# A feed-forward of seven block products throughout, in two phases through DRAM

## The chip, the cores and the metric

The kernel runs on one core of one Trainium2 chip. The metric is the device time of one execution in microseconds. The core has TensorE (PE: matmuls; PEld: its weight loads), VectorE (DVE), ScalarE (ACT) and GpSimd (POOL), and a queue SP from which this kernel starts its transfers.

## The reference, cut to what matters

A decoder of two layers takes 1024 prompt rows and 32 sample rows of width 1024, 1056 rows in all, in fp32. Each layer mixes tokens, adds the result to x, and then runs a feed-forward block of inner width 2816, which is what changes here:

```python
h = rmsnorm(x, gain)
gate, up = split(h @ w_ffn_in, 2)     # 1024 -> 2 x 2816
x = x + (silu(gate) * up) @ w_ffn_out # 2816 -> 1024
```

Outputs are both groups' rows and the new states of the mixers; none of the mixers' code changes.

## The kernel before, in words

All rows of x stay in SBUF as nine tiles (eight of 128 rows, one of the 32 sample rows). An fp32 operand of a product is split into a high part, which ScalarE copies to the rounded format fp32r, and a low part, the difference, which GpSimd or VectorE subtracts. A product is three passes: high x high, low x high, high x low.

The norm ahead of a feed-forward (`norms`) walks over the tiles: TensorE multiplies the last output group of the mixer, VectorE adds it into x, ScalarE squares and scales the row, TensorE transposes it (L1792), VectorE applies the gain, ScalarE makes the high part, GpSimd the low part (L1082).

`ffn(L)` then walks over 22 chunks of 128 inner features. A chunk is 72 matmuls of 352 columns for the gate and 72 for the up features (`feat_mm`, L1690): three groups of rows by eight k by three passes. ScalarE applies SiLU, VectorE multiplies (`gated`). Two chunks make a pair. The product of a pair's features with the output weight (256 features) is made for the 1024 prompt rows as seven block products for eight: sums of blocks of `gated` (VectorE: `x_pair_sum`) meet sums of blocks of the weight (GpSimd: `w_pair_sum`, L1096). Its groups of three matmuls of 512 columns (`pair_group`, L1744, L1745, L1751) stand between the matmuls of the next pair, nine of which lie from one group to the next, and VectorE adds each result straight into x (L1177). The last pair is multiplied plainly at the end (`outs`, L1728, L1772): in layer 0 inside the norm of layer 1, in layer 1 with nothing after it but the stores.

The order on each engine is written out in the program; engines meet by semaphores. A call such as `wait(pe, uV, c, "m2")` waits for a named step of a chunk. SP issues all loads in the order of the code.

## Time and profile before

| what | us |
|---|---|
| median of 3 runs (lowest, highest) | 2836.83 (2836.31, 2838.09) |
| span of the profiled execution | 2839.4 |
| busy in it: PE, PEld | 2671.9, 2415.4 |
| busy in it: DVE, POOL, ACT | 1585.9, 853.9, 815.6 |
| feed-forward of layer 0, first product to last pair's | 764.3 to 1492.1 |
| feed-forward of layer 1, the same | 2078.9 to 2804.2 |

The profile is of one execution; its span runs from its first instruction to its last and stands for that execution's own time. Busy times of different engines overlap. TensorE's loads of weights (PEld) run beside its matmuls. In rows of the profile "L1690" is line 1690 of the kernel before; "<-" between names reads "written from", and "<-" inside brackets names what ended an idle time.

### The profile page before, as it was taken

Reading aid. Unit: us, or ns where it says so; the run is one execution under the profiler, and the core shown is the slowest. Engines: PE = TensorE matmul, PEld = TensorE weight load, DVE = VectorE, ACT = ScalarE, POOL = GpSimd, SP = SyncE. Lnnn points to the kernel's source line nnn. Section 1 sums busy time; section 2 is a strip of 40 time slices with the busy share of each in tenths; the row PEclk is TensorE's granted clock in tenths of the full one; section 3 lists DMA queues with packets and bytes.
Section 4 is the critical chain, followed back from the end, with each engine's and each line's share of the span. In section 5 each row is a group of like instructions: output and inputs, shape, how many; then the busy total and the mean of one; then the engine's idle time right before and its main releaser. Section 6 shows DMA issues by size and latency. Waiting matters only on the chain.

```text
span 2839.4 us, 42638 instructions
## 1 busy us (share of the span) xinstructions
PE 2671.9 (94%) x15984; PEld 2415.4 (85%) x15984; DVE 1585.9 (56%) x2698; ACT 815.6 (29%) x1450; POOL 853.9 (30%) x522
## 2 busy tenths in 40 slices
PE   5889999999799999999998888888899999999998
PEld 5669999998699999999996767767599999999997
DVE  4343544444446666666664353565536666666665
ACT  4431122122522222222216342444542222222220
POOL 5003332233433333333324100110143333333330
PEclk9899999999899999999998899999899999999999
DMA  4221011110211211111110231101111111121111
GB/s 133 66 60 54 22 48 54 39 46 8 68 45 45 54 49 44 44 44 44 44 53 23 67 87 26 23 23 42 31 45 45 44 44 52 52 54 48 44 30 62
DMA packets 186036, 135.47 MB, mean 48 GB/s; under 512 B 19617, under 2 KB 175457, under 8 KB 185889
## 3 DMA queue, kind: packets, MB, share of 16 engines
q1 hardware_dynamic: 181760, 129.69, 16.5%
q10 hardware_dynamic: 4160, 4.19, 0.5%
q8 instruction: 79, 1.29, 0.2%
q14 instruction: 37, 0.30, 0.0%
HBM read 124.61 MB, written 11.27 MB: 48 GB/s over the span
## 4 chain that ended last, share of the span: by engine, by line
PE 86%; ACT 4%; DVE 4%; PEld 2%; issue 2%; POOL 1%; DMA 0%; SPq 0%; PEldq 0%; ACTq 0%; DVEq 0%
PE ps L1690 50%; PE ps L1751 14%; PE ps L1728 8%; PE ps L2043 3%; PE ps L1886 1%; PE ps L1897 1%; PE ps L1916 1%; POOL w_lo L634 1%; ACT normed L658 1%; PEld ps L1717 1%; PEld ps L1690 1%; ACT w_hi L630 1%; PE ps L1744 1%; PE ps L1745 1%; PE ps L1930 1%
## 5 line engine op out<-in xcount | busy, mean ns | idle before, releaser
L1177 DVE TENSOR_TENSOR x<-x,ps 128x512 f32<-128x512 f32 (+1 forms) x1086 | 706.1, 684 | 423.0 <-PE ps L1751 370.9
L1690 PE MATMUL ps<-hT_hi,w_hi 128*128 128x352 f32 x2976 | 679.9, 331 | 20.2 <-POOL w_lo L634 19.6
L1690 PE MATMUL ps<-hT_lo,w_hi 128*128 128x352 f32 x2976 | 672.5, 328 | 0.0
L634 POOL TENSOR_TENSOR w_lo<-w_raw,w_hi 128x1024 fp32r<-128x1024 f32 x150 | 366.6, 2460 | 1007.9 <-ACT w_hi L630 835.6
L1690 PE MATMUL ps<-hT_hi,w_lo 128*128 128x352 f32 x2976 | 667.7, 327 | 0.1
L1690 PEld LDWEIGHTS ps<-hT_hi,w_lo 128*128 128x128 f32 x2976 | 533.0, 191 | 58.5 <-issue 1.6
L1690 PEld LDWEIGHTS ps<-hT_hi,w_hi 128*128 128x128 f32 x2976 | 515.2, 192 | 24.8 <-issue 13.8
L1690 PEld LDWEIGHTS ps<-hT_lo,w_hi 128*128 128x128 f32 x2976 | 517.0, 191 | 5.4 <-issue 3.9
L1751 PE MATMUL ps<-w_pair_hi,m_hi_lo 128*128 128x512 f32 x1120 | 350.0, 394 | 0.0
L1102 POOL TENSOR_TENSOR w_pair_lo<-w_pair_sum,w_pair_hi 128x512 fp32r<-128x512 f32 x100 | 128.4, 1292 | 435.6 <-ACT w_pair_hi L658 435.6
L1728 PE MATMUL ps<-w_hi,m_hi_lo 128*128 128x512 f32 (+1 forms) x688 | 229.9, 416 | 18.4 <-POOL w_lo L634 8.6
L658 ACT ACTIVATE m_hi_lo<-x_pair_sum 128x512 fp32r<-128x512 f32 x100 | 62.6, 632 | 554.2 <-PE ps L1751 322.0
L1751 PE MATMUL ps<-w_pair_lo,m_hi_lo 128*128 128x512 f32 x560 | 219.8, 392 | 0.0
L1751 PEld LDWEIGHTS ps<-w_pair_hi,m_hi_lo 128*128 128x128 f32 x1120 | 195.3, 188 | 0.0
L1728 PEld LDWEIGHTS ps<-w_hi,m_hi_lo 128*128 128x128 f32 (+1 forms) x688 | 118.5, 186 | 59.2 <-DVE x L1180 19.5
L1102 POOL TENSOR_TENSOR w_pair_lo<-w_pair_raw,w_pair_hi 128x512 fp32r<-128x512 f32 x40 | 50.9, 1295 | 311.7 <-ACT w_pair_hi L658 311.7
L1728 PE MATMUL ps<-w_lo,m_hi_lo 128*128 128x512 f32 (+1 forms) x344 | 139.2, 405 | 0.0
L1096 POOL TENSOR_TENSOR w_pair_sum<-w_pair_raw 128x512 f32<-128x512 f32 x100 | 126.8, 1295 | 0.0
L1751 PEld LDWEIGHTS ps<-w_pair_lo,m_hi_lo 128*128 128x128 f32 x560 | 105.0, 188 | 24.6
L846 ACT ACTIVATE w_hi<-w_raw 128x1024 fp32r<-128x1024 f32 x88 | 88.1, 1048 | 110.5 <-DVE gated L1177 110.0
L1180 DVE SCALAR_TENSOR_TENSOR x<-ps,hg_row_rstd,x 128x512 f32<-128x512 f32 (+1 forms) x108 | 79.1, 749 | 62.7 <-issue 33.5
L658 ACT ACTIVATE gated<-ps 128x1056 f32<-128x1056 f32 x44 | 46.5, 1056 | 219.7 <-PE ps L1690 219.7
(251 smaller groups left out, 3003.7 us busy)
## 6 DMA issues: line engine op xcount, KB each, us to landing
w_raw<-in_w_ffn_in_dram SPq DMA_DIRECT2D x176, 256.0 KB, 3.1
w_pair_raw<-in_w_ffn_out_dram SPq DMA_DIRECT2D x88, 256.0 KB, 4.3
w_raw<-in_w_in_hgrn_dram SPq DMA_DIRECT2D x52, 256.0 KB, 4.7
w_raw<-in_w_out_dram SPq DMA_DIRECT2D x32, 256.0 KB, 4.0
w_raw<-in_w_in_swa_dram SPq DMA_DIRECT2D x24, 256.0 KB, 3.9
x<-in_x_prompt_dram SPq DMA_DIRECT2D x8, 512.0 KB, 10.0
w_raw<-in_w_mem_kv_dram SPq DMA_DIRECT2D x16, 256.0 KB, 6.5
cache<-in_cache_mem_k_dram SPq DMA_DIRECT2D x4, 1024.0 KB, 7.2
```

The costliest lines, as they stand in the source:

```text
L630: nc.scalar.activation(slot(0, s), raw[:, raw_slot(j), :], ACT.Copy).then_inc(w_hi, 1)
L634: nc.gpsimd.tensor_tensor(slot(1, s), raw[:, z, :], slot(0, s).bitcast(F32), ALU.subtract).then_inc(w_lo, 1)
L658: nc.scalar.activation(out, in_, fn, **kw).then_inc(steps.sem, 1)
L846: nc.scalar.activation(slot(0, (ODD if odd else EVEN)[z]), raw[:, z, :], ACT.Copy).then_inc(w_hi, 1)
L1096: nc.gpsimd.tensor_tensor(ysum[:, Y_BUF[p], :], y_block(*a), y_block(*b), ALU.add if sign > 0 else ALU.subtract).then_inc(yP.sem, 1)
L1102: nc.gpsimd.tensor_tensor(ycomb[1][:, RING[p], :], y_source(p), ycomb[0][:, RING[p], :].bitcast(F32), ALU.subtract).then_inc(yP.sem, 1)
L1177: return V_.tensor_tensor(out, a, b, op)
L1180: return V_.scalar_tensor_tensor(out=out, in0=a, scalar=s, in1=b, op0=op0, op1=op1)
L1690: return mmul(ps[:, b0 + g, 0:TW], slot(a, s)[:, P * k:P * k + P], hT[b][:, k, TW * g:TW * g + TW], start=m < 3, stop=m >= 69)
L1728: ins = mmul(ps[0:rows(i), b0 + n, :], m_rows(b, p, i), slot(a, s)[:, 512 * n:512 * n + 512], start=q == 0, stop=q == len(steps) - 1)
L1751: ins = mmul(ps[:, b, :], xcomb[v][RING[p]][:, P * j:P * j + P], ycomb[a][:, RING[p], :], start=q == 0, stop=q == 2)
L2043: ins = mmul(ps[:, 6 + l % 2, 64 * i:64 * i + 64].rearrange("p (b w) -> p b w", w=w), K[:, P * i:P * i + P], qv, start=True, stop=True)
```

## The change

The feed-forward is cut into two phases.

Phase one makes all gated features. The 1056 rows are two halves of 528, and gate and up weights of a chunk with the two halves of k make a block matrix of two by two. A chunk (`window`) is seven block products (`product`) of 4 k by 3 passes by 2 groups of 264 columns, whose sums of row blocks (T1 to T4) are built once per layer in a norm of its own (`up_norm`, tiles in the order `ORD`), and whose sums of weight blocks (S1 to S4) GpSimd makes for each chunk. The first chunk takes its products in the order `UP_FIRST`; its weight sums are made in `first_sums`, called after the sample rows' tile. The gated rows of each chunk are stored to DRAM (`spill`). The sample rows' output is two plain fp32 matmuls a chunk (`sample_down`), which gather in one bank over all chunks.

Phase two multiplies the 1024 gated prompt rows with the output weight, again as seven block products, each over 11 of the 22 chunks: 77 slots of 12 matmuls of 512 columns, in the order `DOWN`. For each slot SP loads blocks of gated rows and of the weight, VectorE makes the sum and low part of the row block, GpSimd those of the weight block, ScalarE both high parts, into rings of four. Only the seven products' ends are added into x. The norm of layer 1 waits for these adds, and y is stored in two halves of four tiles.

The diff, cut; the constants come first, then SP, ScalarE, GpSimd, VectorE and TensorE:

```diff
+HC = 528
+HS0 = 512
+HS1 = TS // 2
+KH = KT // 2
+NK = NCH // 2
+ORD = [0, 1, 2, 3, 8, 4, 5, 6, 7]
+S_POS = ORD.index(8)
+UP_W = ["A11", "S2", "A12", "S3", "S1", "A22", "S4"]
+UP_X = ["B11", "T2", "B21", "T3", "T1", "T4", "B22"]
+UP_BANK = [4, 0, 4, 0, 2, 4, 2]
+UP_START = [True, True, False, False, True, True, False]
+UP_RING = [0, 1, 2, 3, 0, 1, 2]
+UP_FIRST = [0, 2, 1, 3, 4, 5, 6]
 X_OF = [((0, 1), -1, (0, 0)), ((0, 0), 0, None), ((0, 0), 1, (1, 0)), ((0, 1), 1, (1, 1)),
         ((1, 1), 0, None), ((0, 0), 1, (1, 1)), ((1, 0), -1, (1, 1))]
 Y_OF = [((0, 0), 1, (0, 1)), ((0, 1), -1, (1, 1)), ((1, 1), 0, None), ((0, 0), 0, None),
         ((1, 0), -1, (0, 0)), ((0, 0), 1, (1, 1)), ((1, 0), 1, (1, 1))]
 ADD_TO = [[(1, 1, 1)], [(0, 1, 1), (1, 1, 1)], [(0, 0, -1), (0, 1, 1)], [(1, 0, 1), (1, 1, -1)],
           [(0, 0, 1), (1, 0, 1)], [(0, 0, 1), (1, 1, 1)], [(0, 0, 1)]]
+DOWN = [2, 1, 6, 5, 4, 3, 0]
+NSLOT = 7 * NK
+BANKS = [(4, 5, 0, 1), (2, 3, 6, 7)]
...
+                def spill(c):
+                    for h in range(2):
+                        sp.dma_start(rows_out[P * c:P * c + P, 512 * h:512 * h + 512],
+                                     gated[:, h, HS1 * h:HS1 * h + HS0]).then_inc(spilled, 16)
+                def window(c, e, first=False, loads=True):
+                    if not first:
+                        wait(sp, uV, c + (N - 1), "m2")
+                        spill(c - 1)
+                        wait(sp, uS, c + (N - 1), "o")
+                        down_load(c)
+                    if loads:
+                        wait(sp, wL, c + N, "l5")
+                        for b in range(4):
+                            block_load(c + 2, e, b)
...
+                def x_load(a, h, k):
+                    sp.dma_start(xblk[a, h][k][:, :], rows_out[P * (NK * a + k):P * (NK * a + k) + P, 512 * h:512 * h + 512]
+                                 ).then_inc(x_block_in[a, h][k], 16)
...
+            for half in range(2):
+                sp.wait_ge(down_added, DOWN_ADDED[7] + DOWN_ADDED[7 if half else 5])
+                for i in range(4 * half, 4 * half + 4):
+                    sp.dma_start(y_prompt[0, i * P:(i + 1) * P, :], x[:, i, :]).then_inc(stored_y, 16)
...
+                        elif t == NPT:
+                            act.wait_ge(sample_added, 3)
                         else:
-                            act.wait_ge(x_added, first * OUTG + 2 * t + 2)
+                            act.wait_ge(down_added, DOWN_ADDED[7])
...
+            def up_norm(L, r0, middle):
...
+                        for o in ("B22", "T2", "T3", "T1"):
+                            ins = sub_(top[o][1][:, :, c:c + n], stage[o, 1][:, :, c:c + n],
+                                       top[o][0][:, :, c:c + n].bitcast(F32))
+                    ins.then_inc(nP.sem, 1)
+                    if i == NPT:
+                        middle()
+                wait(pool, zA, L, "t4")
+                sub_(top["T4"][1], stage["T4", 1], top["T4"][0].bitcast(F32)).then_inc(zP.sem, 1)
...
-                def products(t, n):
-                    los(n, (2, 3))
-                    split(2 * t + 1, True)
-                    wait(pool, yP, n, "l1")
-                    sums(n, (5, 6))
-                    los(n, (4, 5, 6))
...
+                def window(c, e, n, last=False):
+                    w_lo_of(c, e, 4)
+                    w_lo_of(c, e, 5)
+                    if not last:
+                        blocks(1 - e, n, (2, 3))
+                        wait(pool, wL, c, "l4")
+                        w_sum(c + 1, 1 - e, 1)
+                    w_lo_of(c, e, 6)
+                    if not last:
+                        blocks(1 - e, n, (0, 1))
+                        w_sum(c + 1, 1 - e, 2)
+                        w_sum(c + 1, 1 - e, 3)
+                        wait(pool, wL, c, "l6")
+                        w_sum(c + 1, 1 - e, 4)
+                        for q in range(4):
+                            w_lo_of(c + 1, 1 - e, q)
+                def first_sums():
+                    pool.wait_ge(out_ready, OUTG * FOUT0[L])
+                    blocks(0, NK * L + 1, range(4))
+                    for k in (1, 2, 3, 4):
+                        w_sum(N, 0, k)
...
+                def y_sum(s):
+                    u, k, *_, ya, sign, yb = down_sources(s)
+                    if not sign:
+                        return
+                    y_ready(pool, L, s)
+                    pool.wait_ge(dP, NSLOT * L + s - 3)
+                    nc.gpsimd.tensor_tensor(ring_raw[w_ring_slot(s)][:, :], y_of(s, ya)[:, :], y_of(s, yb)[:, :],
+                                            ALU.add if sign > 0 else ALU.subtract).then_inc(dY, 1)
+                def y_lo(s):
+                    u, k, *_, ya, sign, yb = down_sources(s)
+                    r = w_ring_slot(s)
+                    pool.wait_ge(dYA, NSLOT * L + s + 1)
+                    src = ring_raw[r] if sign else y_of(s, ya)
+                    sub_(ring[1][r][:, :], src[:, :], ring[0][r][:, :].bitcast(F32)).then_inc(dYL, 1)
+                for s in range(NSLOT):
+                    if s + 1 < NSLOT:
+                        y_sum(s + 1)
+                    y_lo(s)
...
+                def sums(p):
...
+                    wait(dve, nG, r, "g1")
+                    tt(at_("T1", 1), at_("T1", 0), at_("T3", 0), ALU.subtract).then_inc(zV.sem, 1)
+                    wait(dve, zV, a, "t1")
+                    tt(at_("T2", 1), at_("B22", 1), at_("T1", 1), ALU.subtract).then_inc(zV.sem, 1)
+                    wait(dve, zV, a, "t2")
+                    tt(at_("T4", 1), at_("T2", 1), at_("T3", 1), ALU.subtract).then_inc(zV.sem, 1)
+                    wait(dve, nP, r0 + (0 if i == NPT else i - 3), "lo")
+                    tt(at_("T3", 1), at_("B22", 1), at_("T1", 0), ALU.subtract).then_inc(zV.sem, 1)
...
-                def add(n, k):
...
-                        tt(dst, dst, src, ALU.add if sign > 0 else ALU.subtract).then_inc(pair_added, 1)
...
+                def window(c, first=False, between=lambda k: None):
+                    wait(dve, uP, c, "p2" if first else "p1")
+                    wait(dve, uA, c, "c1")
+                    if not first:
+                        wait(dve, uV, c - 1, "m2")
+                    tt(U2, Y, P1S, ALU.add).then_inc(uV.sem, 1)
+                    wait(dve, uP, c, "p3")
+                    tt(U3, Y, P1S, ALU.add).then_inc(uV.sem, 1)
+                    wait(dve, uP, c, "p4")
+                    wait(dve, uV, c, "s4")
+                    tt(C22, Z, U3, ALU.add).then_inc(uV.sem, 1)
+                    between(0)
+                    wait(dve, uP, c, "p5")
+                    tt(U3, U3, X, ALU.subtract).then_inc(uV.sem, 1)
+                    wait(dve, uA, c, "g1")
+                    wait(dve, uV, c, "c21")
...
+                    tt(gated[:, 0, :], flat(GA), flat(U3)).then_inc(uV.sem, 1)
+                    wait(dve, uP, c, "p6")
+                    tt(U2, Z, U2, ALU.add).then_inc(uV.sem, 1)
+                    wait(dve, uA, c, "g2")
+                    tt(gated[:, 1, :], flat(U2), flat(C22)).then_inc(uV.sem, 1)
...
+                def x_sum(s):
...
+                    tt(xring_raw[s % 4][:, :], xblk[xa][k][:, :], xblk[xb][k][:, :],
+                       ALU.add if sign > 0 else ALU.subtract).then_inc(dX, 1)
+                def x_lo(s):
...
+                    tt(xring[1][s % 4][:, :], src[:, :], xring[0][s % 4][:, :].bitcast(F32), ALU.subtract).then_inc(dXL, 1)
...
+                            dst = x[:, 4 * h + j, 512 * n:512 * n + 512]
+                            tt(dst, dst, ps[:, BANKS[u % 2][j], :], ALU.add if sign > 0 else ALU.subtract
+                               ).then_inc(down_added, 1)
...
-            def pair_group(n, k, L):
...
-                def chunk(c, odd, between):
...
-                    for m in range(144):
...
-                        ins = feat_mm(g, 0, m) if m < 72 else feat_mm(u, 3, m - 72)
...
+                def product(c, q, first=False, done=None):
+                    if q == 0 and not first:
+                        wait(pe, uV, c - 1, "c21")
+                        wait(pe, uA, c - 1, "g1")
+                    if q == 1 and not first:
+                        wait(pe, uV, c - 1, "s4")
+                    if q == 2:
+                        wait(pe, uA, c, "c1")
+                    if q == 3:
+                        wait(pe, uV, c, "s2")
...
+                    wait(pe, wL, c, f"l{UP_FIRST.index(q) if first else q}")
...
+                    for k in range(KH):
+                        for v, (a, b) in enumerate(PASS):
+                            for g in range(2):
+                                ins = mmul(ps[:, b0 + g, 0:HC // 2], ring[a][r][:, P * k:P * k + P],
+                                           xo[b][:, k, HC // 2 * g:HC // 2 * g + HC // 2],
+                                           start=UP_START[q] and k + v == 0, stop=k == KH - 1 and v == 2,
+                                           skip_group_check=True)
+                    ins.then_inc(uP.sem, 1)
+                def sample_down(c, start=False, stop=False):
+                    wait(pe, uV, c, "m2")
+                    pe.wait_ge(down_loaded, 16 * c + 16)
+                    for n in range(2):
+                        ins = mmul(ps[TS * n:TS * n + TS, 6, :], gated.rearrange("p h t -> p (h t)")[:, HS0:HS0 + TS], wdown[:, 512 * n:512 * n + 512],
+                                   start=start, stop=stop, skip_group_check=True)
+                    ins.then_inc(uS.sem, 1)
+                def window(c, start=False):
+                    for q in range(7):
+                        product(c, q)
+                        if q == 1:
+                            sample_down(c - 1, start)
...
+                for q in UP_FIRST:
+                    if q == 0:
+                        wait(pe, nP, r0 + S_POS, "lo")
+                    if q == 1:
+                        wait(pe, nP, r0 + NT - 1, "lo")
+                        wait(pe, nG, r0 + NT - 1, "g1")
+                    if q == 5:
+                        wait(pe, zP, L, "t4")
+                    product(N, q, first=True)
...
+                    pe.wait_ge(dXL, NSLOT * L + s + 1)
+                    pe.wait_ge(dYL, NSLOT * L + s + 1)
+                    for j in range(4):
+                        for v, (a, b) in enumerate(PASS):
+                            ins = mmul(ps[:, BANKS[u % 2][j], :], xring[b][s % 4][:, P * j:P * j + P],
+                                       ring[a][w_ring_slot(s)][:, :], start=k == 0 and v == 0, stop=k == NK - 1 and v == 2)
+                    ins.then_inc(dP, 1)
...
-                last_out = dict(o=FOUT0[L], j=None, srcs=[(0, EVEN[0]), (1, EVEN[1])], ready=last_ready(L))
-            outs(**last_out)
```

## Rows read from the trace of the kernel before

**Rows 1.** Windows: stretch, us, busy PE PEld DVE ACT POOL, PEclk, DMA share, GB/s.

```profile
813.80:1492.10 678.30, 678.30 (x3801) 633.36 (x3800) 457.70 (x670) 144.25 (x217) 244.87 (x155) 1.00 0.18 47
764.30:813.80 49.50, 49.50 (x291) 49.46 (x290) 5.58 (x7) 9.79 (x12) 19.62 (x12) 0.94 0.24 65
1492.10:1559.60 67.50, 53.63 (x296) 43.87 (x294) 31.88 (x57) 44.41 (x62) 31.02 (x14) 0.89 0.09 24
2804.20:2839.40 35.20, 27.66 (x108) 20.52 (x107) 16.86 (x24) 1.08 (x1) 0.00 (x0) 0.89 0.31 123
10.00:20.00 10.00, 6.97 (x31) 6.21 (x32) 8.18 (x16) 7.46 (x15) 4.33 (x2) 1.00 1.05 370
```

**Rows 2.** Chain of waits, 2100 to 2840: its summary by line and one piece.

```profile
by line: PE ps L1690 66.2%; PE ps L1751 26.2%; PE ps L1728 3.2%; PE ps L1744 1.3%; PE ps L1745 1.3%; DVE x L1177 0.5%; PE ps L1772 0.4%; DVE gated L1177 0.2%; DVE m_hi_lo L1177 0.2%; ACT m_hi_lo L658 0.1%; DVE x_sample_sum L1573 0.1%; issue
...
2191.69 4.38 PE ps L1690 x27
```

**Rows 3.** Order of time of TensorE: start, us, line, out<-in, weights, columns, count.

```profile
922.85 0.62 PE L1751 MATMUL ps<-w_pair_hi,m_hi_lo 128*128 128x512 f32 x2
...
925.00 0.63 PE L1751 MATMUL ps<-w_pair_hi,m_hi_lo 128*128 128x512 f32 x2
```

**Rows 4.** Order of time of TensorE, 1722.6 to 1724: first and last of ten.

```profile
1722.68 0.28 PE L1717 MATMUL ps<-w_hi,hT_lo 128*128 128x256 f32 x1
...
1723.74 0.28 PE L1717 MATMUL ps<-w_hi,hT_lo 128*128 128x256 f32 x1
```

**Rows 5.** Order of time of TensorE, 174 to 177: plain fp32 matmuls, then the next.

```profile
174.59 1.93 PE L1976 MATMUL ps<-cache,sample_probT 128*32 128x256 f32 x32
176.46 0.75 PE L1690 MATMUL ps<-hT_lo,w_hi 128*128 128x352 f32 x3
```

**Rows 6.** Order of time of TensorE at 58: one plain fp32 matmul (two records).

```profile
58.12 1.13 PE L1835 MATMUL ps<-k_mem_squares,consts 128*128 128x512 f32 x2 [2.31 <-DVE v_mem L1242]
```

**Rows 7.** Order of time of GpSimd, 1027 to 1064.

```profile
1027.47 5.21 POOL L634 TENSOR_TENSOR w_lo<-w_raw,w_hi 128x1024 fp32r<-128x1024 f32 x2
...
1054.54 4.78 POOL L634 TENSOR_TENSOR w_lo<-w_raw,w_hi 128x1024 fp32r<-128x1024 f32 x2 [4.69 <-ACT w_hi L846]
...
1059.29 3.79 POOL L1096 TENSOR_TENSOR w_pair_sum<-w_pair_raw 128x512 f32<-128x512 f32 x3
```

**Rows 8.** Order of time of VectorE, 758 and 1026 to 1031.

```profile
758.07 1.39 DVE L1180 SCALAR_TENSOR_TENSOR x<-ps,hg_row_rstd,x 32x512 f32<-32x512 f32 x2
...
1026.27 1.29 DVE L1177 TENSOR_TENSOR m_sample_hi_lo<-m_sample_sum,m_sample_hi_lo 128x32 fp32r<-128x32 f32 x1
...
1028.08 2.34 DVE L1177 TENSOR_TENSOR m_hi_lo<-gated,m_hi_lo 128x512 fp32r<-128x512 f32 x1
```

**Rows 9.** Order of time of GpSimd at the end of the norm in layer 0.

```profile
762.33 5.39 POOL L1082 TENSOR_TENSOR hT_lo<-normed_gained,hT_hi 128x1024 fp32r<-128x1024 f32 x3 [0.99 <-ACT hT_hi L658]
```

**Rows 10.** Order of time of TensorE: first feed-forward product of layer 0.

```profile
764.34 0.66 PE L1690 MATMUL ps<-hT_hi,w_hi 128*128 128x352 f32 x1
```

**Rows 11.** Order of time of TensorE: first feed-forward product of layer 1.

```profile
2078.90 0.43 PE L1690 MATMUL ps<-hT_hi,w_hi 128*128 128x352 f32 x1
```

**Rows 12.** ScalarE and TensorE: first norm of layer 0, first product after it.

```profile
7.17 1.06 ACT L658 ACTIVATE normed<-mem_rows 128x1024 f32<-128x1024 f32 x1 [1.41 <-DMA mem_rows<-in_mem_prompt_dram]
...
63.76 0.66 PE L1690 MATMUL ps<-hT_hi,w_hi 128*128 128x352 f32 x1 [3.91 <-POOL w_lo L634]
```

**Rows 13.** DMA issues: out<-in, queue, count, KB each, median us from issue to landing.

```profile
w_raw<-in_w_ffn_in_dram SPq DMA_DIRECT2D x176, 256.0 KB, 3.1
...
out_y_prompt_dram<-x SPq DMA_DIRECT2D x8, 512.0 KB, 2.6
```

**Rows 14.** Lines by form: busy us, mean ns of one | idle before, released by.

```profile
L1177 DVE TENSOR_TENSOR x<-x,ps 128x512 f32<-128x512 f32 x1072 | 696.7, 684 | 418.2 <-PE ps L1751 370.9 <-PE ps L1728 42.3 <-PE ps L1772 4.8
...
L1177 DVE TENSOR_TENSOR x_pair_sum<-gated 128x512 f32<-128x512 f32 x100 | 67.1, 688 | 4.8
...
L658 ACT ACTIVATE m_hi_lo<-x_pair_sum 128x512 fp32r<-128x512 f32 x100 | 62.6, 632 | 554.2 <-PE ps L1751 322.0 <-DVE x_pair_sum L1177 232.2
```

More of the change, by code:

```diff
@@ new lines, in _ @@
+                j = max(j for j in range(MIX0[L], FFN0[L]) if raw_slot(j) == 2)
+                sp.wait_ge(w_hi, j + 1)
+                sp.wait_ge(w_lo, j + 1)
+                block_load(1, 1, 0)
+                block_load(1, 1, 1)
+                sp.wait_ge(out_ready, OUTG * FOUT0[L])
+                block_load(1, 1, 2)
+                block_load(1, 1, 3)
+                down_load(0)
+                window(0, 0, first=True)
+                for c in range(1, NCH):
+                    window(c, c % 2, loads=c < NCH - 2)
@@ new lines, in y_stream_load @@
+                def y_stream_load(s, a, n, k):
+                    i = stream_count(s)
+                    if i >= NSTR:
+                        back = max(v for v in range(NSLOT) if stream_count(v) == i - NSTR
+                                   and stream_count(v + 1) > i - NSTR)
+                        sp.wait_ge(dY, YSUMS[NSLOT] * L + YSUMS[back + 1])
+                    sp.dma_start(ystr[i % NSTR][:, :], y_rows(a, n, k)).then_inc(y_stream_in[i % NSTR], 16)
+                sp.wait_ge(spilled, 32 * (last))
@@ new lines, in _ @@
+                wait(sp, wL, last, "l5")
+                for k in range(NK):
+                    if k == 0:
+                        wait(sp, uP, last, "p0")
+                    x_load(0, 0, k) if k < 8 else None
+                    if k == 0:
+                        wait(sp, uP, last, "p1")
+                    x_load(1, 0, k) if k < 8 else None
+                    if k == 6:
+                        wait(sp, uP, last, "p2")
+                    if k == 8:
+                        wait(sp, uP, last, "p3")
+                        wait(sp, uV, last, "m2")
+                        spill(NCH - 1)
+                        x_load(0, 0, k)
+                        x_load(1, 0, k)
+                    if k == 9:
+                        x_load(0, 0, k)
+                        x_load(1, 0, k)
+                    if k == 10:
+                        x_load(0, 0, k)
+                        sp.wait_ge(spilled, 32 * (last + 1))
+                        x_load(1, 0, k)
+                    y_keep_load(1, 1, k)
@@ L697, in norms @@
                         norm_hi(r0 + i - 2, dst, c0, m)
-                    if i < len(srcs) and first is not None:
+                    if i < len(srcs) and second:
                         src, m, dst, c0 = srcs[i]
@@ L1208, in norms @@
                     t = i - 2 if mem else i
-                    if o is not None and 0 <= t < NT:
-                        for n in range(2):
-                            add_group(o * OUTG + 2 * t + n, t, n, scaled)
                     if i >= 2:
@@ L2177, in ffn @@
[L2177 to L2194 removed]
+                N = NCH * L
```

839 lines of the change are left out of this document (439 added, 400 removed).

## The prediction

> **What bounds the kernel now.** I read five views, in this order. The table of windows comes first [rows 1]: inside layer 0's feed-forward loop TensorE is busy for all of 678.3 us of 678.3 at a granted clock of 1.00 (2.4 GHz), while VectorE has 458 us of work, ScalarE 144 and GpSimd 245. So the loops are bound by the number and length of matmuls and by nothing else. The reader should also see the stretches that touch them: the first two chunks (49.5 us), the border to layer 1 (67.5 us, TensorE busy 53.6) and the tail (35.2 us). Second, the chain of waits over layer 1's feed-forward [rows 2] is TensorE in the gate/up line, the pair products and the last outputs; other engines hold some 2%. So work moved between the other engines is free until one of them needs longer than TensorE. Third, TensorE's order of time gives the prices. 27 gate/up matmuls of 352 columns take 4.38 us [rows 2], 0.162 each. From one pair group to the next are 2.15 us [rows 3], of which nine at 0.162 are 1.46, so 512 columns cost 0.230. Nine starts of 256 columns span 1.06 us [rows 4], 0.118 each. Fourth are GpSimd and VectorE side by side [rows 7, 8], which decides the case. Last come the first products after the norms, the border and the transfers [rows 9 to 13], and the mean durations by line [rows 14].
>
> **Up phase, per chunk.** Removed: 144 matmuls of 352 columns. Added: 7 products of 24 matmuls, 168 of 264 columns. The trace has no 264; between 256 and 352 the price rises by (0.162 - 0.118)/96 per column, so 0.118 + 8 x 0.00046 = 0.1217, and 168 x 0.1217 = 20.4 us. Bounds: 0.118 (19.8 us) and 0.123 (20.7).
> The sample rows' output is now two plain fp32 matmuls of 512 columns a chunk, in two groups of 32 rows. 16 such matmuls of 256 columns (two records each), over four such groups, held TensorE from 174.59 to 176.46 [rows 5]; that is four at once at 0.47 per 256 columns, so a pair of 512 that runs side by side is 0.95. One after the other, at the 1.13 of the fp32 matmul of 512 columns [rows 6], a pair is 2.3. The former has the same weight width, so I take 0.95: a window is 21.4 us.
> GpSimd has 7 low parts and 4 block sums of 512 a window, 11 x 1.26 = 13.9 us (three such operations took 3.79 [rows 7]); ScalarE 7 copies at 0.63 [rows 14] and three of 528; VectorE 7 of 528. All fit under 21.4. A bank is handed from one product to another with at least one product of 24 x 0.122 = 2.9 us between; the evacuation behind it (0.7 on VectorE, up to 1.3 more where it waits for GpSimd) fits. If not, a loss of 1 us a window is 44 in all, the bound that I keep. On SP's queue the blocks of a chunk are asked for two windows (43 us) ahead, against 3.1 us to land [rows 13]; the spill and the row of the output weight have a window. I cost these at nothing.
>
> **Down phase, per layer.** Removed: the pair products between the up matmuls, the last outputs and most of the 1072 adds into x [rows 14] (48 a layer now, off TensorE's path). Added: 77 slots of 12 matmuls of 512 columns, 77 x 12 x 0.230 = 212.5 us. Each slot needs fresh operands: GpSimd a sum of weight blocks and a low part, VectorE a sum of row blocks and a low part, ScalarE two copies (1.3 us). GpSimd alone, 2.5 us, would stay under the slot's 2.76. But VectorE's two operations read both inputs from SBUF. In the trace such an operation does not run beside GpSimd's: one of 32 elements took 1.29 us and one of 512 took 2.34 while GpSimd was busy [rows 8], against 0.69 [rows 14], and the two GpSimd operations around the latter took 5.21 instead of 4.78 [rows 7]. Operations of VectorE with an input in PSUM show no such wait. So a VectorE operation of 512 takes 0.43 to 0.5 away from GpSimd; I take 0.5.
> Slots by kind: products 0, 5 and 6 have both sums (33 slots): 2.5 + 2 x 0.5 = 3.5. Products 1 and 4 have the weight sum alone (22): 3.0. Products 2 and 3 have no weight sum (22): TensorE's 2.76. In all 115.5 + 66.0 + 60.7 and 1 for the turn between phases: 243 us. Bounds: TensorE alone, 216.5 (with 4 for the turn, which nothing then hides), and the lock for VectorE's whole 0.69, 33 x 3.88 + 22 x 3.19 + 60.7 = 259, with the turn 260.
> The row says that GpSimd lost 0.43 for one operation. The Trainium skill, in "SBUF — State Buffer", section "Who interferes with whom", makes the shared ports of VectorE and GpSimd an exclusive lock, taken against a VectorE operation with two SBUF inputs; in "SBUF: two separate sides" it is held for the whole instruction. By the row the phase is 243 us, by the whole instruction 260; that rule is a rival below.
> Blocks in flight: at most 121 of 256 KB in 243 us, 130 GB/s; from 10 to 20 us the queue moved 370 [rows 1]. Hidden.
>
> **The norm ahead of it.** First products start at 764.34 and 2078.90 [rows 10, 11]. Product 1, the third of the changed kernel's first window, waits for the whole chain on GpSimd, which starts near 759.5, when the last out group has been added (the operation at 758.07 [rows 8]): four weight sums 5.0, sixteen low parts 20.0 and T4 of 2112 columns 4.95 (two of 1024 are 4.78 [rows 7]), one more low part 1.25, together 31.2; sixteen VectorE sums at 0.5 of lock, 8; some 4 in which GpSimd waits for held-up sums and ScalarE's copies. It ends at 802.7, 38.4 later than before, when three low parts of 5.39 [rows 9] were left. For layer 1 I take the same. Cover: only two of the seven products can run before. Bounds 28 (no lock) and 45.
>
> **Sum per layer.** From that product on: 5 x 2.92 + 21 x 21.4 + 2.4 of cold clock (the first two chunks took 49.5 us [rows 1], 291 x 0.162 is 47.1) + 243 = 709.4. Before: 727.8 (764.3 to 1492.1) and 725.3 (2078.9 to 2804.2). Gains 18.4 and 15.9, less 38.4 twice: +20.0 and +22.5.
> **Border.** The last outputs ran inside the norm of layer 1. Before, 67.5 us [rows 1]; in layer 0, with no outputs inside, the same norm took 56.6 from its first operation to the first product [rows 12]. After: 2.6 for the last four adds (0.69 each at most [rows 14]), then 56.6, so -8 (bounds -11, and +3 if the outputs were wholly hidden in it).
> **Tail.** 35.2 before [rows 1]. After: four last adds 2.6, then 2 MB still to store: 5.7 at 370 GB/s [rows 1], 2.6 for one to land [rows 13], 1 for the end: 12, so -23 (bounds -27, and -15 at the 123 GB/s of this stretch).
> All: +20.0 + 22.5 - 8 - 23 = +11.5. The span of 2839.4 becomes 2851; the runs' median lies 2.6 below the profiled span, so 2849 us.
>
> **The rivals.** Each changes one step of the sum.
> 1. *Two engines side by side* (the other side). If the lock does not cost GpSimd throughput, the down phase is TensorE's own: -26.5 a layer, and the norm -10.6: 2849 - 74 = 2775. For: VectorE's sums ran at 0.69 in the mean [rows 14]. Against: the held-up operations [rows 7, 8]. It wins once GpSimd's slot falls under 2.76 us; 2837 is reached at a mean slot of 3.08, against 3.16 here.
> 2. *The lock for the whole instruction*: +17 a layer, 2883.
> 3. *Sample matmuls one after the other*: 44 x 1.35 = +59, 2908. For: they stand alone between fp32r products. Against: the four groups at once [rows 5].
> 4. *A hand-over of banks shows*, 1 us a window: +44, 2893. For: a VectorE operation that waits for GpSimd then has an evacuation queued behind it.
> 5. *The shorter matmuls reach their column rate.* At 2.4 GHz 264 columns are 110 ns, not 122: 44 x 168 x 0.012 = -89, so 2760; 256 columns at 118 instead of 107 speak against it [rows 4]. The Trainium skill's "TensorE: Matmul & The Clock Gate", section "Back-to-back issue gap", gives N/2.4 + 2.5 ns, 112.5 for 264; the trace disagrees (109 by it for 256, 118 measured).
>
> **Chances.** The forecast, at 2825 to 2880 by itself, has 0.55; rival 1 has 0.17, rival 2 0.08, rival 3 0.07, rival 4 0.10, rival 5 0.03. 0.2% is 5.7 us, about what a measurement of this kernel can tell from no change. Faster: rivals 1 and 5 with 0.16 of the forecast, where prices come out below the middle, 0.36. Same: 0.13 of the forecast. Slower: the rest, 0.51. The range 2765 to 2895 takes in rivals 1, 2 and 4 and leaves out rivals 3 and 5 and the outer parts of the others, some 0.2.
>
> **What would show it.** Windows of 21.4 us with TensorE always busy; a down stretch near 243 us in which TensorE waits before slots of products 6, 5 and 0 for GpSimd's low parts, and not in products 2 and 3; the first window's product 1 near 803 and 38 later than before in layer 1; a tail of 12 us. I would be wrong if TensorE's idle time in the down phase also lowers its clock (0.89 in stretches with a fifth idle [rows 1]), if VectorE and not GpSimd is the late one, or if the windows have gaps.

## The result and the profile after

The changed kernel took 2844.02 us (median of 11 runs, 2839.99 to 2850.89) against 2836.31 for the kernel before in the same sessions (11 runs, 2829.9 to 2840.56): ratio 1.0031, 95% interval 1.0021 to 1.0041. It is slower by about 9 us; 2849 was forecast. The profiled span is 2842.2 us.

TensorE's busy time fell from 2671.9 to 2577.8 us. So the change did take 94 us of matmuls away, and waiting took them back. The table of windows of the changed kernel (columns as in [rows 1]) shows where: the norm of layer 0 from the first out group to product 1, seventeen chunks of the up phase, the down phase of layer 0, the border, the down phase of layer 1 and the tail.

```profile
723.60:795.90 72.30, 35.88 (x174) 28.52 (x174) 46.14 (x69) 40.66 (x73) 50.21 (x39) 0.74 0.05 15
839.20:1206.80 367.60, 367.60 (x2927) 350.90 (x2926) 108.48 (x119) 101.29 (x170) 245.59 (x187) 1.00 0.31 97
1266.30:1505.80 239.50, 227.02 (x928) 170.57 (x928) 203.18 (x178) 88.89 (x151) 208.58 (x130) 1.00 0.39 128
1505.80:1564.70 58.90, 32.10 (x187) 28.34 (x186) 18.20 (x37) 42.84 (x61) 30.60 (x14) 0.69 0.09 28
2592.50:2832.50 240.00, 226.76 (x928) 170.64 (x928) 202.25 (x178) 88.90 (x151) 207.34 (x130) 1.00 0.38 127
2832.50:2842.20 9.70, 0.13 (x1) 0.00 (x0) 2.48 (x4) 0.00 (x0) 0.00 (x0) 0.67 0.54 216
```

In the up phase TensorE is busy for all of the stretch at a granted clock of 1.00, as in the loop before [rows 1]. In the norm it is busy for half of 72.3 us, and in the down phases for 227 of 240, with GpSimd at 207 to 209 and VectorE at 202 to 203 beside it.

The chain of waits of the changed kernel over chunks of the up phase (start, us, what) gives the price of a window: 168 matmuls of 264 columns in 20.64 us, 0.1229 each, and the sample rows' pair (four records) in 0.98.

```profile
818.68 20.64 PE ps L2405 x168
839.32 0.98 PE ps L2416 x4
840.30 20.64 PE ps L2405 x168
```

The down phase is seen best with three engines in order of time, here in product 6, whose slots need both sums: GpSimd, then VectorE, then TensorE's first matmul of a slot.

```profile
1340.89 1.82 POOL L1262 TENSOR_TENSOR w_ring_l<-w_ring_sum,w_ring_h 128x512 fp32r<-128x512 f32 x1
1342.67 1.75 POOL L1354 TENSOR_TENSOR w_ring_sum<-y_stream,y_keep 128x512 f32<-128x512 f32 x1
1344.38 1.83 POOL L1262 TENSOR_TENSOR w_ring_l<-w_ring_sum,w_ring_h 128x512 fp32r<-128x512 f32 x1
1346.17 1.75 POOL L1354 TENSOR_TENSOR w_ring_sum<-y_stream,y_keep 128x512 f32<-128x512 f32 x1
```

```profile
1340.89 0.68 DVE L1408 TENSOR_TENSOR x_ring_sum<-x,x 128x512 f32<-128x512 f32 x1
1341.50 1.77 DVE L1408 TENSOR_TENSOR x_ring_l<-x_ring_sum,x_ring_h 128x512 fp32r<-128x512 f32 x1
1343.19 1.27 DVE L1408 TENSOR_TENSOR x<-x,ps 128x512 f32<-128x512 f32 x2
1344.39 0.68 DVE L1408 TENSOR_TENSOR x_ring_sum<-x,x 128x512 f32<-128x512 f32 x1
1344.99 1.77 DVE L1408 TENSOR_TENSOR x_ring_l<-x_ring_sum,x_ring_h 128x512 fp32r<-128x512 f32 x1
```

```profile
1342.86 0.47 PE L2461 MATMUL ps<-w_ring_h,x_ring_h 128*128 128x512 f32 x1 [0.45 <-POOL w_ring_l L1262]
...
1346.35 0.47 PE L2461 MATMUL ps<-w_ring_h,x_ring_h 128*128 128x512 f32 x1 [0.44 <-POOL w_ring_l L1262]
```

From one slot to the next are 3.49 us (3.40 in most other slots of products 6 and 5). GpSimd has two operations in them and never rests: they start 1.78 and 1.71 us apart, where 1.25 is their length alone [rows 7]. VectorE's low part is in flight for 1.77 us, of which 1.1 is a wait for GpSimd's operation; the adds into x, with one input in PSUM, take 1.27 for two, as before. TensorE waits 0.45 us a slot for the weight's low part.

TensorE's order of time from the first out group to product 1 shows the norm. The first fence is layer 0 of the kernel before and the same row of its layer 1, the second the changed kernel's layer 0.

```profile
729.92 1.19 PE L1728 MATMUL ps<-w_hi,m_hi_lo 128*128 128x512 f32 x2 [0.54 <-issue]
...
2041.58 0.73 PE L1772 MATMUL ps<-w_hi,m_hi_lo 128*128 128x512 f32 x2 [0.94 <-DVE m_hi_lo L1177]
```

```profile
723.60 1.19 PE L2002 MATMUL ps<-w_hi,m_hi_lo 128*128 128x512 f32 x2 [0.54 <-issue]
...
788.33 0.81 PE L2405 MATMUL ps<-up_B_0dt.float32r,w_ring_h 128*128 128x264 f32 x2 [9.79 <-ACT up_p L792]
...
795.94 0.48 PE L2405 MATMUL ps<-up_T_0dt.float32r,w_ring_h 128*128 128x264 f32 x2 [3.13 <-POOL w_ring_l L1262]
```

Before, 34.4 us lie between that out group and the first product of the feed-forward [rows 10]; now 72.3 to product 1, 37.9 more. (The mixer ahead ended 6.3 us earlier in this execution than in the profiled one of the kernel before; between executions of one stretch of unchanged code this place moved by up to 8.5 us, so the stretches are compared from their own start.) Product 2, the one that starts at 788.33, waited for ScalarE's copy `up_p`, queued behind the whole norm there.

The chain of waits of the changed kernel for the last tile of this norm: the first and the last of VectorE's four sums, GpSimd's low parts (the fourth of the four in one row is T4's), and the low part of a weight block.

```profile
775.93 1.72 DVE up_T_1dt.float L1408
...
781.11 1.58 DVE up_T_1dt.float L1408
...
786.25 8.33 POOL up_T_1dt.float32r L1262 x4
794.57 1.23 POOL w_ring_l L1262
```

### The profile page after: what moved, and what is told of

Read it like the earlier page. It is cut to its first block, busy times and chain, and to the rows that moved or that the text cites. A ratio compares the mean times of both kernels' runs of the same rounds, so it can differ in the third digit from the quotient of the medians.

```text
span 2842.2 us, 43725 instructions
## 1 busy us (share of the span) xinstructions
PE 2577.8 (91%) x17008; PEld 2268.3 (80%) x17008; DVE 1362.9 (48%) x2020; ACT 961.6 (34%) x1782; POOL 1421.1 (50%) x982
## 4 chain that ended last, share of the span: by engine, by line
PE 72%; POOL 10%; DVE 6%; ACT 5%; issue 3%; PEld 2%; DMA 0%; SPq 0%; PEldq 0%; DVEq 0%; ACTq 0%; POOLq 0%
PE ps L2405 31%; PE ps L1964 14%; PE ps L2461 6%; PE ps L2002 6%; POOL w_ring_sum L1354 4%; POOL w_ring_l L1262 4%; PE ps L2288 3%; DVE up_T_1dt.float L1408 2%; PE ps L2416 2%; PE ps L2131 1%; PE ps L2142 1%; PE ps L2161 1%; POOL w_lo L768 1%; ACT normed_rows L792 1%; PEld ps L1991 1%
## 5 line engine op out<-in xcount | busy, mean ns | idle before, releaser
L1262 POOL TENSOR_TENSOR w_ring_l<-w_sum,w_ring_h 128x512 fp32r<-128x512 f32 x176 | 245.8, 1397 | 177.8 <-ACT w_ring_h L1034 177.8
L2405 PE MATMUL ps<-up_T_0dt.float32r,w_ring_h 128*128 128x264 f32 x1408 | 288.0, 286 | 7.6 <-POOL w_ring_l L1262 6.0
L2405 PE MATMUL ps<-up_T_1dt.float32r,w_ring_h 128*128 128x264 f32 x1408 | 286.7, 285 | 0.0
L2405 PE MATMUL ps<-up_T_0dt.float32r,w_ring_l 128*128 128x264 f32 x1408 | 286.6, 285 | 0.0
L2461 PE MATMUL ps<-w_ring_h,x_ring_h 128*128 128x512 f32 x616 | 251.2, 408 | 26.6 <-POOL w_ring_l L1262 17.2
L2461 PE MATMUL ps<-w_ring_l,x_ring_h 128*128 128x512 f32 x616 | 244.2, 396 | 0.0
L2461 PE MATMUL ps<-w_ring_h,x_ring_l 128*128 128x512 f32 x616 | 243.8, 396 | 0.0
L1964 PE MATMUL ps<-hT_hi,w_hi 128*128 128x352 f32 x864 | 209.4, 344 | 20.2 <-POOL w_lo L768 19.6
L2405 PEld LDWEIGHTS ps<-up_T_1dt.float32r,w_ring_h 128*128 128x128 f32 x1408 | 219.0, 189 | 0.0
L1964 PE MATMUL ps<-hT_lo,w_hi 128*128 128x352 f32 x864 | 203.6, 333 | 0.0
L1964 PE MATMUL ps<-hT_hi,w_lo 128*128 128x352 f32 x864 | 199.1, 331 | 0.1
```

Source lines behind the costliest of these rows:

```text
L1262: return nc.gpsimd.tensor_tensor(out, a, b, ALU.subtract)
L1964: return mmul(ps[:, b0 + g, 0:TW], slot(a, s)[:, P * k:P * k + P], hT[b][:, k, TW * g:TW * g + TW], start=m < 3, stop=m >= 69)
L2405: ins = mmul(ps[:, b0 + g, 0:HC // 2], ring[a][r][:, P * k:P * k + P], xo[b][:, k, HC // 2 * g:HC // 2 * g + HC // 2], start=UP_START[q] a ...
L2461: ins = mmul(ps[:, BANKS[u % 2][j], :], xring[b][s % 4][:, P * j:P * j + P], ring[a][w_ring_slot(s)][:, :], start=k == 0 and v == 0, stop= ...
```

## The experiments

Times are medians; ratios are against the kernel before on the same chip. "First product", "product 6" and so on are stretches of layer 0's down phase, worked out from TensorE's order of time as the start of a product's first matmul to that of the next; 11 slots of 12 matmuls. Where a norm is the subject, "product 1" and "product 2" are those of the up phase's first window.

| kernel | product 2 | 1 | 6 | 5 | 4 | 3 | 0 | phase, us |
|---|---|---|---|---|---|---|---|---|
| changed | 34.2 | 32.0 | 37.8 | 36.5 | 32.5 | 30.9 | 35.6 | 239.4 |
| all on VectorE | 37.5 | 30.9 | 31.5 | 30.9 | 30.9 | 30.9 | 31.5 | 224.2 |
| low part on VectorE | 37.4 | 30.9 | 31.5 | 33.1 | 30.9 | 30.9 | 30.9 | 225.7 |
| no row sums | 32.4 | 30.9 | 32.3 | 32.5 | 32.4 | 30.9 | 30.9 | 222.4 |
| all on VectorE, turn mended | 32.3 | 30.9 | 31.5 | 30.9 | 30.9 | 30.9 | 31.5 | 219.0 |

**All operands of the down phase on VectorE.** GpSimd's two operations move over, with the same waits.

```diff
+                def y_sum(s):
...
+                    dve.wait_ge(dP, NSLOT * L + s - 3)
+                    tt(ring_raw[w_ring_slot(s)][:, :], y_of(s, ya)[:, :], y_of(s, yb)[:, :],
+                       ALU.add if sign > 0 else ALU.subtract).then_inc(dY, 1)
...
                         x_sum(s + 1)
+                        y_sum(s + 1)
                     x_lo(s)
+                    y_lo(s)
```

> In the down phase VectorE makes all four operand parts (sum and low part of row block and of weight block) and GpSimd none. Theory A (exclusion): a VectorE operation with two SBUF inputs costs 0.61 us when GpSimd is silent, so slots with both sums need 4 x 0.61 plus adds, about 2.9, the others TensorE's 2.76; the phase falls from 239 to about 221 us, the kernel from 2844 to about 2808. Rival B (those VectorE operations are slow by themselves, 1.4 us as in the changed kernel's mean): slots of 5 us, phase above 330, the kernel above 3000. Rival C (the operands' latency through the ring binds, not an engine's throughput): phase stays near 239.

Measured: 2817.71 us, ratio 0.993 (0.9913 to 0.9947). The slots fell to TensorE's own 2.81, so rivals B and C fall. The two rows below, lines by form of the down phase of layer 0, are the low parts of the weight and of the row block in this run; the next two are the same work in the changed kernel, there on GpSimd and VectorE.

```profile
L1403 DVE TENSOR_TENSOR w_ring_l<-w_ring_sum,w_ring_h 128x512 fp32r<-128x512 f32 x55 | 37.7, 685 | 0.0
L1403 DVE TENSOR_TENSOR x_ring_l<-x_ring_sum,x_ring_h 128x512 fp32r<-128x512 f32 x55 | 37.6, 684 | 0.0
```

```profile
L1262 POOL TENSOR_TENSOR w_ring_l<-w_ring_sum,w_ring_h 128x512 fp32r<-128x512 f32 x55 | 92.1, 1675 | 0.1
L1408 DVE TENSOR_TENSOR x_ring_l<-x_ring_sum,x_ring_h 128x512 fp32r<-128x512 f32 x55 | 79.9, 1455 | 0.1
```

VectorE's operation is no slower in itself: 684 ns with GpSimd silent, 1455 with it busy. Four of them on one engine fit a slot in which two and two on two engines did not. The kernel gained 26 us and not the 36 expected. In layer 0 the first product got 3.3 us longer (in layer 1, where the granted clock stayed at 1.00 behind its waits, it took 34.4), and in each layer TensorE waited 2.91 us ahead of the first slot, where the changed kernel waited 0.44. The run on the turn between the phases returns to that.

**Only the weight's low part on VectorE.** The lines of `y_lo` above move, those of `y_sum` stay on GpSimd.

> In the down phase only the low part of the weight block moves from GpSimd to VectorE; GpSimd keeps the sums of weight blocks. Theory A: GpSimd's one operation of 1.25 and VectorE's three at 0.43 to 0.5 exclude each other and sum to 2.55 to 2.75 a slot, just under 2.76; phase about 218 to 224, kernel about 2805. Rival B: VectorE's three at 1.4 are 4.2 a slot, phase about 300. Rival C: near 239. If GpSimd alone were late and nothing excluded anything: 217, the same as A here.

Measured: 2818.6 us, ratio 0.9937 (0.9921 to 0.9954). One operation of 1.25 and three at 0.44 to 0.5 fit 2.81, and the slots say so in all products but one: product 5 took 3.0 a slot. There VectorE and not GpSimd is the late one: GpSimd's sum starts just ahead of VectorE's row sum, which four times in a row took 1.2 or 1.8 us instead of 0.68, and TensorE waited twice, 0.46 and 0.45 us, for VectorE's low part. Why this happens in product 5 and not in product 6 is not shown.

**No row sums.** VectorE keeps its low part; the sums of row blocks are gone (every entry of `X_OF` is a single block), and ScalarE gets two waits of its own ahead of the first slots.

```diff
-X_OF = [((0, 1), -1, (0, 0)), ((0, 0), 0, None), ((0, 0), 1, (1, 0)), ((0, 1), 1, (1, 1)),
+X_OF = [((0, 1), 0, None), ((0, 0), 0, None), ((0, 0), 0, None), ((0, 1), 0, None),
...
```

> The sums of row blocks are left out (the first block is used alone, so the output is not the reference's); GpSimd's work stays as it is. Theory A: with one VectorE operation of 0.45 less, slots with both sums go from 3.3 to about 3.0, slots with the row sum alone stay at TensorE's 2.76, slots of products 1 and 4 stay near 2.93: phase about 228 to 231 instead of 239, kernel about 2825. Rival D (GpSimd is late by its own length, VectorE takes nothing from it): no change, 239 and 2844.

Measured in one run: 2812.78 us, phase 222.4. This is the run that tells exclusion from a GpSimd that is merely slow: its work is untouched, and yet its slots of products 6 and 5 fell from 3.4 and 3.3 to 2.95, those of product 4 stayed at 2.95. The windows of product 6, the changed kernel's and this run's, columns as before:

```profile
1332.50:1370.20 37.70, 33.49 (x132) 23.94 (x132) 37.70 (x31) 13.36 (x22) 37.70 (x23) 1.00 0.31 98
```

```profile
1333.20:1365.60 32.40, 32.39 (x134) 24.03 (x132) 18.64 (x20) 12.69 (x22) 32.40 (x23) 1.00 0.35 107
```

GpSimd (the last of the five busy times) fills the whole stretch in both, with 23 operations, in 37.7 us and in 32.4. One VectorE operation fewer a slot gave it 0.48 us back. The phase gained more than the expected 10, since the first product, product 1 and product 0 were shortened too.

**Half of the sample rows' output.** `for n in range(2 if start else 1)` in `sample_down`.

> Of the two plain fp32 matmuls for the sample rows only the first is issued from the second chunk on (the second half of the sample output is left out). If the pair runs side by side, a window loses nothing: 21.6 us, kernel 2844. If they run one after the other, a window loses half of the 0.98: 21.1 us, kernel about 2822.

Measured in one run: 2845.7 us. A window's chain in this run, one matmul of 512 columns (two records) instead of two:

```profile
863.53 0.98 PE ps L2416 x2
864.51 20.64 PE ps L2405 x168
```

One costs 0.98 us and two cost 0.98: they run side by side, and rival 3 falls.

**The norm's low parts on VectorE.** For tiles 4 to 7 the four low parts follow one tile later on VectorE.

```diff
+                    wait(dve, nH, r, "hi")
...
+                    for o in ("B22", "T2", "T3", "T1"):
+                        ins = tt(top[o][1][:, :, c:c + n], stage[o, 1][:, :, c:c + n],
+                                 top[o][0][:, :, c:c + n].bitcast(F32), ALU.subtract)
```

> In the norm ahead of the feed-forward the low parts of the four tiles of the second half (16 operations) move from GpSimd to VectorE; the down phase stays as changed. Theory A (VectorE's sums, each held up to 1.65 us by GpSimd's low parts, pace the norm): a tile takes VectorE 2 adds, 2 gains, 4 sums and 4 low parts at about 0.61, 7.5 us instead of 9.5, and T4's low part starts some 3 us earlier after the last tile: product 1 comes 8 to 10 us earlier in each layer, the kernel near 2826. Rival B (GpSimd's total work paces it): 20 of its 31 us go, product 1 comes 15 to 20 us earlier, the kernel near 2808. Rival C (ScalarE's order paces it): no change, 2844.

Measured: 2843.12 us, ratio 1.0027 (1.0017 to 1.0036); product 1 came 71.5 us after the first out group, against 72.3. Only rival C's number came. The chain of waits of one tile in this run shows why A failed:

```profile
771.15 1.67 ACT up_T_0dt.float32r L986 x3
772.82 0.53 ACT up_B_0dt.float32r L1003
773.37 0.69 DVE up_B_1dt.float32r L1411
774.06 1.81 DVE up_T_1dt.float32r L1411 x3
775.87 0.61 DVE up_T_1dt.float L1411
776.50 0.70 DVE up_T_1dt.float L1411
```

The sums run at 0.6 to 0.7 now, unheld, but 2.5 us of low parts stand between them on the same engine, behind ScalarE's 2.2 us of copies. A tile takes 7.6 us, and the last low part ends no earlier. B does not fit either: 20 us of GpSimd's work left the norm and nothing came of it. What VectorE won from sums no longer held it spent on the low parts. Product 1 stood within 0.1 us behind product 2 here, and that had waited 11.38 us for ScalarE's `up_p`; GpSimd's T4 and the weight's low part ended at the same time. That leaves open what paces the norm; the next run asks it.

**The norm's low parts filled with zeros.** The sixteen operations stay on GpSimd, in their place, but read nothing; the low parts are left out of the products.

```diff
+                            if i < NPT:
+                                ins = nc.gpsimd.memset(top[o][1][:, :, c:c + n].bitcast(F32), 0.0)
+                                continue
```

> The changed kernel; in the norm's second half GpSimd fills the sixteen low parts with zeros (they are left out of the products) where it subtracted: an operation that reads nothing, in the same place and order. Theory A (a row over VectorE's sums and ScalarE's copies, lengthened by the exclusion): the sums of tiles 5 to 7 run unheld at 0.7 instead of 1.65, a tile takes about 6 us instead of 6 to 9.5, and product 1 comes 6 to 10 us earlier, 62 to 66 us after the first out group instead of 72.3. Rival B (GpSimd's work in a row, as predicted): 16 to 20 us earlier, 52 to 56. Rival C (the row without the exclusion): at most 3 us earlier, the time of the last tile's low parts.

Measured in one run: 2822.69 us; product 1 came 63.9 us after the first out group. VectorE's sums of a tile in order of time, in the changed kernel and in this run, and GpSimd's filling of three parts in this run:

```profile
764.56 1.64 DVE L1408 TENSOR_TENSOR up_T_1dt.float<-up_B_1dt.float,up_T_1dt.float 128x512 f32<-128x512 f32 x1
766.23 1.64 DVE L1408 TENSOR_TENSOR up_T_1dt.float<-up_T_1dt.float,up_T_1dt.float 128x512 f32<-128x512 f32 x1
```

```profile
767.61 0.69 DVE L1411 TENSOR_TENSOR up_T_1dt.float<-up_T_1dt.float,up_T_1dt.float 128x512 f32<-128x512 f32 x1
768.41 0.69 DVE L1411 TENSOR_TENSOR up_T_1dt.float<-up_B_1dt.float,up_T_0dt.float 128x512 f32<-128x512 f32 x1
```

```profile
767.67 1.46 POOL L1278 MEMSET up_T_1dt.float32r<- 128x512 f32 x3
```

That is theory A's number. 8.4 us come from sums that are no longer held and from the last tile's own low parts; the rest of the 38 stays without any of these low parts, in the row over VectorE and ScalarE. An operation of GpSimd's that only writes and reads nothing did not hold the sums: they ran at 0.69 beside it. But the 8.4 us are what the low parts cost only as long as ScalarE's order stands. TensorE's order of time in this run has product 1 (the second row) right behind product 2, which had waited for `up_p`:

```profile
780.17 0.81 PE L2408 MATMUL ps<-up_B_0dt.float32r,w_ring_h 128*128 128x264 f32 x2 [6.24 <-ACT up_p L792]
...
785.60 0.41 PE L2408 MATMUL ps<-up_T_0dt.float32r,w_ring_h 128*128 128x264 f32 x2
```

No run joins the zeros with the order of the run "T4 later", and none shortens the row over VectorE and ScalarE: that the rest lies there is read off the chain of waits and not shown by a run.

**Both moves together, in two forms.** The edits above, with all or only the low parts of the down phase on VectorE.

> Both moves together: VectorE makes all operands of the down phase and the low parts of the norm's second half. The places lie one behind the other in time, so theory A adds them up: 2817.7 less 16 to 20, about 2800. If the gain of one were the other's, it would stay near 2817.

> The low parts alone move to VectorE, in the down phase and in the norm's second half; GpSimd keeps the sums of weight blocks. Theory A: 2818.6 less 16 to 20, about 2800, the same as with all of it moved, since both leave the down phase at TensorE's own pace.

Measured: 2813.63 us, ratio 0.9917 (0.99 to 0.9934), and 2818.31 us, ratio 0.9938 (0.9922 to 0.9955). Nothing was to be had of the norm's move here either; both expectations were off by its supposed gain.

**T4 later.** ScalarE copies the first product's bank before the last tile's high parts, T4's high part comes behind the parts of product 1 on ScalarE, its low part behind that of product 4 on GpSimd.

```diff
+                    if p == NT + 1:
+                        mid()
...
                     w_lo_of(c, e, 4)
+                    if first:
+                        wait(pool, zA, L, "t4")
+                        sub_(top["T4"][1], stage["T4", 1], top["T4"][0].bitcast(F32)).then_inc(zP.sem, 1)
```

> The changed kernel with one order: ScalarE copies the first product's bank (c1) before the last tile's high parts, and the high and low part of T4 come behind the parts that product 1 needs, on ScalarE and GpSimd. Theory A: T4's low part of 4.95 us no longer stands in front of product 1, and product 2 runs before the last tile is ready; product 1 comes some 5 us earlier in each layer, at about 67 us after the first out group instead of 72.3, and the kernel falls by 10 to about 2834, level with the kernel before. Rival C (the first window is held by something after product 1): no change, 2844.

Measured: 2837.09 us, ratio 0.9998 (0.9988 to 1.0008), where the changed kernel's was 1.0031. TensorE's order of time in the norm of layer 0:

```profile
723.33 1.19 PE L2010 MATMUL ps<-w_hi,m_hi_lo 128*128 128x512 f32 x2 [0.54 <-issue]
...
778.83 0.51 PE L2413 MATMUL ps<-up_B_0dt.float32r,w_ring_h 128*128 128x264 f32 x2 [0.70 <-ACT up_p L792]
...
791.10 0.78 PE L2413 MATMUL ps<-up_T_0dt.float32r,w_ring_h 128*128 128x264 f32 x2 [9.09 <-POOL w_ring_l L1269]
```

Product 2 starts at 778.83 and product 1 67.8 us after the out group, 4.6 earlier. That is theory A's number: 5 us of the 38 were the order of two operations.

**T4 later with the down phase on VectorE, without and with the norm's low parts.**

> The same order together with VectorE making all operands of the down phase: the two places add up, 2817.7 less 10, about 2808.

> The same as the run before, and the low parts of the norm's second half on VectorE too. In the run with that move alone the last low part ended 65.6 us after the first out group, against 66.0 in the changed kernel, so theory A expects the same as without it, 2805 to 2810. If the move had been hidden only by T4, this one would be 5 to 10 us faster than the run before it.

Measured: 2809.93 us, ratio 0.9904 (0.9887 to 0.9921), and 2812.37 us, ratio 0.9908 (0.9891 to 0.9924). The two places add up, and the norm's move brings nothing also where T4 doesn't cover it. With the norm's move, product 1 waits for VectorE's low part:

```profile
795.15 0.81 PE L2444 MATMUL ps<-up_T_0dt.float32r,w_ring_h 128*128 128x264 f32 x2 [9.65 <-DVE up_T_1dt.float32r L1414]
```

The exclusion has moved along with the work: the last tile's three low parts on VectorE took 5.11 us beside GpSimd's low parts of the weight, where three such took 1.81 with GpSimd silent (the tile shown for the run with the norm's move alone).

**The turn between the phases.** With the edits of the former run (down phase on VectorE, T4 later):

```diff
                     else:
                         x_lo(0)
+                        y_lo(0)
 
                 window(last, between=between)
-                y_lo(0)
...
-                    if s == 2:
+                    if s == 1:
                         sample_down(last, stop=True)
```

> The run with T4 later and all down-phase operands on VectorE, and the turn between the phases mended: the last chunk's sample matmuls stand one slot earlier, and VectorE makes the first weight low part before it waits for the last gated half. In the earlier run TensorE stood idle 2.9 us before the first slot and 2.2 us before the fourth, and the first product took 34.4 to 37.5 us where 11 slots of 2.81 are 30.9. Theory A: the first product falls to 32, 3 to 5 us a layer, the kernel from 2810 to about 2802. If the wait for the last chunk's gated rows merely moves, the two layers keep 34 to 37 us and 2810.

Measured: 2796.01 us, ratio 0.9854 (0.9836 to 0.9872): 14 us and not 8. The first product is 32.3 us in both layers, as theory A had it, and TensorE no longer waits ahead of the phase. Table of windows without the edit, columns as before: the stretches right behind the two waits, in layer 0 and then in layer 1, and one further on:

```profile
1267.00:1270.00 3.00, 2.96 (x7) 2.41 (x8) 1.70 (x3) 1.15 (x2) 0.00 (x0) 0.50 1.05 389
1277.50:1281.00 3.50, 3.46 (x15) 2.85 (x16) 3.50 (x7) 2.31 (x4) 0.00 (x0) 1.00 1.04 376
2573.80:2577.00 3.20, 3.15 (x8) 2.55 (x9) 1.71 (x3) 1.15 (x2) 0.00 (x0) 0.56 1.05 389
2584.40:2588.00 3.60, 3.59 (x9) 2.91 (x10) 3.48 (x6) 2.30 (x4) 0.00 (x0) 0.53 1.00 371
2588.00:2592.00 4.00, 4.00 (x19) 3.23 (x18) 2.81 (x5) 1.16 (x2) 0.00 (x0) 1.00 0.13 48
```

The waits are 2.91 and 2.19 us long in TensorE's order of time. Behind three of the four the granted clock stood at 0.50 to 0.56, the 1.2 GHz level, for some 3 us. The same two waits, 2.91 and 2.19 us, stand in both layers of all six runs that have this turn; behind 15 of these 24 the clock fell so, behind 9 it stayed at 1.00. In all the edit took 2.9 us ahead of the first slot in each layer, and 3.6 and 5.1 from the first product; the expectation had counted the first product alone.

## Why the prediction was right

The direction, the size and the terms of the sum held; how one term, the norm, comes about did not. Step by step, measured against forecast:

- **Up window**: 21.62 us against 21.4. The 0.98 of the sample pair is the 0.95 taken; the 264 columns cost 0.1229 and not 0.1217, 9 us in the whole kernel. TensorE never waited in the windows, so rival 4 falls by the trace; the price is above that at 256 columns, so rival 5 falls too. The Trainium skill's "TensorE: Matmul & The Clock Gate", section "Back-to-back issue gap", gives the formula quoted there for a matmul by itself: 112.5 ns estimated by it, 122.9 measured in this stream.
- **Down phase**: 239.4 and 240.0 us against 243. The exclusion is shown by three runs: the slot is 3.40 to 3.49 us with two operations each (3.5 forecast), 2.95 with VectorE's at one (3.0), and TensorE's own with GpSimd at none. It cost GpSimd 0.44 to 0.5 us an operation, as taken from [rows 7]. The full 0.69 of rival 2 is excluded by the same numbers. The Trainium skill's "SBUF — State Buffer" (section "Who interferes with whom") is borne out in which pairs exclude each other; a lock held for the whole instruction (section "SBUF: two separate sides") would have cost up to the 0.6 to 0.69 that an operation of VectorE's shows; how much of that time the operation itself needs the port no run shows. Two errors were made on the low side, TensorE's slot (2.81 and not 2.76 in an unbroken row of 512-column matmuls) and the turn (3.3 us where 1 was taken), and one on the high side that outweighed them: products 5 and 0 took 3.3 and 3.2 a slot, product 0 behind one that TensorE paced, in which GpSimd could run ahead. In product 0 five of TensorE's six waits end with VectorE's low part and not with GpSimd's, as forecast for all three products; there the two engines' operations take turns at some 1.7 us each. Rival 1 is refuted.
- **Norm**: 37.9 and 36.9 us later (layer 1: 74.2 us from 2045.46 to 2119.69, before 37.3 from 2041.58 to 2078.90) against 38.4. Here the size was right by luck, since the chain was not the one forecast. It was put down to GpSimd's work in a row; the last steps are GpSimd's (the last low parts, T4, the weight's), but before them VectorE's four sums, held up by GpSimd, and ScalarE's copies set the pace: GpSimd stood idle 2.85 and 3.65 us ahead of the low parts of the first two full tiles of that half, waiting for these copies. Of the 20 us of low parts only 8.4 were won with all of them gone. The step that failed is "waits for the whole chain on GpSimd". "Cover: only two of the seven products can run before" was also too kind: only one did, since the second stood behind the copy of a bank in ScalarE's queue; T4 hid that.
- **Border** 58.9 us against 59.2, **tail** 9.7 against 12. In sum 9 us (the difference of the profiled spans, 2.8, and the 6.3 by which the unchanged part ahead was shorter) against 11.5. Part of that closeness is luck too: the 42 windows cost 9 us more than forecast and the two down phases 6.6 less.

From the first product (product 1 afterwards) to the last, the two layers took 1422.6 us instead of 1453.1, although the down phases took some 23 us a layer more than 77 slots of 2.81, 20 of them for two engines that shut each other out and 3 at the turn. With the 8.6 and 25.5 us of border and tail, where outputs had stood exposed, that is 65 us won; the norms took 75.

## What to carry to other kernels

Where the sums of a block algorithm are made on GpSimd and VectorE, add up their times as if they ran on one engine (here, at 512 columns, 1.25 us for each of GpSimd's and 0.45 for each of VectorE's that reads SBUF twice): four of VectorE's at 0.6 beat two and two. The price of such an algorithm is also what its operands need before the first product; look at that stretch by itself, and at the order in it, before counting the matmuls. Mending three such places (operands on one engine, T4 later, the turn) made of the same matmuls a kernel of 2796 us, 1.5% under the one before.

## What was not expected of the hardware

TensorE's granted clock stayed at 1.00 through the whole down phase although 5% of it was idle, in gaps of 0.35 to 0.45 us a slot; but a single wait of 2.2 to 2.9 us at the turn was followed by some 3 us at the 1.2 GHz level in 15 of the 24 cases seen. Two plain fp32 matmuls of 512 columns into separate groups of 32 rows took the time of one, 0.98 us.
